# The first pass over eight experts written out instead of looped, on three engines

### Which function is being tuned?

```python
def swiglu(x, w_gate_up, w_down):
    gu = x @ w_gate_up
    g, u = jnp.split(gu, 2, axis=-1)
    return (jax.nn.silu(g) * u) @ w_down

def moe_swiglu(x, w_router, w_gate_up, w_down):
    logits = (x @ w_router).astype(jnp.float32)
    top_vals, top_idx = lax.top_k(logits, TOP_K)
    gates = jax.nn.softmax(top_vals, axis=-1)
    combine = jnp.sum(jax.nn.one_hot(top_idx, N_EXPERTS, dtype=jnp.float32)
                      * gates[..., None], axis=-2).astype(x.dtype)
    out = jnp.zeros_like(x)
    for e in range(N_EXPERTS):
        out = out + combine[..., e:e + 1] * swiglu(x, w_gate_up[e], w_down[e])
    return out
```

### Which lines change?

For the first pass (`experts(False)`, on each of the three engines) the six experts of the loop are written out one after the other, with `it` the constant 0, so that their waits and the columns of the routing tables are constants. The second pass keeps its loop. The loop of SyncE that issues the loads is as it was.

```diff
@@ -718,9 +718,13 @@ (ScalarE)
-                with act.Fori(0, EXPERTS // 2 - 1) as it:
-                    for p in range(2):
-                        expert(it, e0 + p, False)
+                if second:
+                    with act.Fori(0, EXPERTS // 2 - 1) as it:
+                        for p in range(2):
+                            expert(it, e0 + p, False)
+                else:
+                    for e in range(EXPERTS - 2):
+                        expert(0, e, False)
                 expert(0, e0 + EXPERTS - 2, False)
                 expert(0, e0 + EXPERTS - 1, True)
@@ -1143,9 +1147,13 @@ (VectorE: the same edit, dve for act)
...
@@ -1565,9 +1573,13 @@ (TensorE)
-                with pe.Fori(0, EXPERTS // 2 - 1) as it:
-                    for p in range(2):
-                        expert(it, e0 + p, False)
+                if second:
+                    with pe.Fori(0, EXPERTS // 2 - 1) as it:
+                        for p in range(2):
+                            expert(it, e0 + p, False)
+                else:
+                    for e in range(EXPERTS - 2):
+                        expert(0, e, False)
                 expert(0, e0 + EXPERTS - 2, False)
                 expert(0, e0 + EXPERTS - 1, True)
```

More of the change, by code:

```diff
@@ L1145, in experts @@
                 lo_moe(0, m0 + AHEAD + 4)
-                with dve.Fori(0, EXPERTS // 2 - 1) as it:
-                    for p in range(2):
-                        expert(it, e0 + p, False)
+                if second:
+                    with dve.Fori(0, EXPERTS // 2 - 1) as it:
+                        for p in range(2):
[3 more added lines that the diff above has]
+                        expert(0, e, False)
                 expert(0, e0 + EXPERTS - 2, False)
```

### What does the profiler show before the change?

One profiled execution on the slowest core, in us unless ns is written; L12 is line 12 of the kernel. 1 busy time (PEld: TensorE's weight loads), 2 busy tenths in 40 slices (PEclk: granted clock), 3 DMA queues, 4 the chain that ended last, 5 costly groups with the idle time before them and its releaser, 6 DMA issues.

```text
span 1345.5 us, 17748 instructions
## 1 busy us (share of the span) xinstructions
PE 1276.4 (95%) x6104; PEld 1053.8 (78%) x6104; DVE 968.8 (72%) x1167; ACT 848.1 (63%) x964; POOL 214.6 (16%) x94
## 2 busy tenths in 40 slices
PE   7998999999999889999998999999999999999994
PEld 6787788888787677888886888887788888888883
DVE  5686543333533647889888789989789989989984
ACT  5456554444556646767776667767577777677773
POOL 5561355555434010000000000000000000000000
PEclk9999999999999998999999999999999999999997
DMA  9351345555351057989989789989789989989941
GB/s 365 133 183 68 115 168 188 188 187 189 127 186 65 32 229 299 365 317 357 371 319 355 282 319 369 357 315 371 283 314 371 344 327 369 345 334 369 356 183 49
DMA packets 49489, 351.94 MB, mean 262 GB/s; under 512 B 5872, under 2 KB 6144, under 8 KB 7040
## 3 DMA queue, kind: packets, MB, share of 16 engines
q1 hardware_dynamic: 49376, 350.80, 69.9%
q10 hardware_dynamic: 32, 0.02, 0.0%
HBM read 349.73 MB, written 1.05 MB: 261 GB/s over the span
## 4 chain that ended last, share of the span: by engine, by line
PE 83%; DVE 7%; ACT 4%; issue 4%; DMA 1%; DVEq 0%; SPq 0%; ACTq 0%
PE ps L1218 25%; PE ps L1220 25%; PE ps L1219 25%; PE ps L1472 2%; DVE w_lo L1028 2%; PE ps L1496 1%; ACT w_hi L649 1%; DVE x_lo L1055 1%; DVE scratch L913 1%; ACT scratch L575 1%; ACT w_hi L433 1%; DMA raw<-pre_stream 1%; PE ps L1337 1%; PE ps L1300 1%; DVE x_lo L769 0%
## 5 line engine op out<-in xcount | busy, mean ns | idle before, releaser
L1028 DVE TENSOR_TENSOR w_lo<-raw,w_hi 128x2048 fp32r<-128x2048 f32 x261 | 596.4, 2289 | 73.5 <-ACT w_hi L649 67.7
L649 ACT ACTIVATE w_hi<-raw 128x2048 fp32r<-128x2048 f32 x261 | 499.3, 1918 | 43.0 <-PE ps L1220 43.0
L1218 PE MATMUL ps<-w_hi,x_hi 128*128 128x512 f32 x1152 | 462.0, 401 | 16.8 <-DVE w_lo L1028 15.7
L1220 PE MATMUL ps<-w_hi,x_lo 128*128 128x512 f32 x1152 | 451.5, 392 | 0.0
L1219 PE MATMUL ps<-w_lo,x_hi 128*128 128x512 f32 x1152 | 450.6, 391 | 0.0
L1218 PEld LDWEIGHTS ps<-w_hi,x_hi 128*128 128x128 f32 x1152 | 217.4, 189 | 61.5 <-DVE w_lo L1028 18.2
L742 DVE TENSOR_TENSOR w_lo<-raw,w_hi 128x1408 fp32r<-128x1408 f32 (+3 forms) x73 | 128.9, 1769 | 183.4 <-ACT w_hi L433 183.4
L1220 PEld LDWEIGHTS ps<-w_hi,x_lo 128*128 128x128 f32 x1152 | 217.1, 188 | 46.6
L1219 PEld LDWEIGHTS ps<-w_lo,x_hi 128*128 128x128 f32 x1152 | 217.7, 189 | 41.9
L433 ACT ACTIVATE w_hi<-raw 128x2048 fp32r<-128x2048 f32 (+2 forms) x73 | 135.2, 1855 | 150.5 <-PE ps L1220 150.0
L1167 POOL TENSOR_TENSOR w_lo<-raw,w_hi 128x640 fp32r<-128x640 f32 (+2 forms) x70 | 184.9, 2642 | 263.5 <-ACT w_hi L433 263.4
(11 more groups left out here) (168 smaller groups left out, 833.7 us busy)
## 6 DMA issues: line engine op xcount, KB each, us to landing
raw<-moe_stream SPq DMA_DIRECT2D x264, 1024.0 KB, 6.2
raw<-pre_stream SPq DMA_DIRECT2D x67, 1024.0 KB, 5.0
h<-x SPq DMA_DIRECT2D x1, 1024.0 KB, 4.9
out<-xhat SPq DMA_DIRECT2D x2, 512.0 KB, 2.7
cst<-consts SPq DMA_DIRECT2D x1, 576.0 KB, 9.6
raw<-final_norm SPq DMA_DIRECT2D x1, 512.0 KB, 3.6
raw<-pre_stream SPq DMA_DIRECT2D x1, 288.0 KB, 6.7
cst<-consts SPq DMA_DIRECT2D x1, 64.0 KB, 1.9
```

Of the source, the lines that this page charges most:

```text
L649: nc.scalar.activation(w_hi[:, (PRE + m) % SPLIT, :], raw_at(s, UNIT), ACT.Copy).then_inc(hi_made, 1)
L1028: nc.vector.tensor_tensor(w_lo[:, i, :], raw_at(s, UNIT), w_hi[:, i, :].bitcast(F32), ALU.subtract).then_inc(lo_made_dve, 1)
L1218: pe.matmul(dst, xh, wh, start=first, stop=False)
L1220: return pe.matmul(dst, xl, wh, start=False, stop=last)
```

### What were the times without the change?

| what | value |
|---|---|
| time, median of 3 runs | 1349.59 us (1349.47 to 1350.8) |
| the profiled execution: its own time, its span | 1347.25 us, 1345.5 us |
| TensorE matmul (PE) busy | 1276.4 us, 95% of the span |
| VectorE (DVE), ScalarE (ACT) busy | 968.8 us (72%), 848.1 us (63%) |
| DMA, mean over the span | 262 GB/s |
| chain of waits: PE's share | 83% |

### What was expected?

TensorE sets the pace in the experts, busy 99.0 of 99.8 us; removing its two jumps saves 7.8 + 6.9 = 14.7 us, taking 1349.6 to 1334.9 us. Predicted 1335 us, between 1331 and 1341 us.

### What happened to the run time?

Run time went down by 1.0%.

| | before | after |
|---|---|---|
| time, median of 5 runs | 1349.47 us | 1335.36 us (1334.53 to 1335.68) |
| ratio to before, 95% interval | | 0.9895 [0.9881, 0.991] |
| the profiled execution: its own time, its span | 1347.25 us, 1345.5 us | 1335.43 us, 1333.6 us |

What follows compares the result with a forecast made beforehand.

Steps and rivals of the forecast that it cites:

- The sum: The two stretches with a jump back, beyond 99.8 us each: 7.8 + 6.9 = 14.7 us, all on the end-setting path.
- VectorE's low part: Unit 7 of the expert by the code; the trace blames it for TensorE's 4.91 us wait, the prediction does not.
- an earlier unit: Unit 5 of the expert, which TensorE needs at the first jump, where VectorE's low part is unit 7.
- the gap: TensorE's 4.91 us idle before its matmul at 736.92 us, taken to be the jump on its own queue.
- the slow clock: Matmuls after each jump at the lower clock, granted 0.97 and 0.98 over the two stretches: the rest of the loss.
- The prediction's rival: Longer code stalls while fetched: three stalls of 7.3 us replace two, 1357 us; chance of slower 0.02.
- the weights fall behind: Claimed not to happen: DMA engines move 348 GB/s at share 0.92, so the ring can follow without the two pauses.

### Why was the prediction right?

- **The cause of the gain.** TensorE jumped back twice to the start of a loop whose body holds two experts, 932 matmuls with their weight loads. The two jumps cost 7.8 and 6.8 us, all on the path that sets the end. Written out on TensorE alone, the kernel takes 1334.26 us against 1349.71 us before; written out on ScalarE and VectorE alone, 1349.7 us. So TensorE's part of the edit is the whole gain, and the other two parts are worth nothing measurable.
- **The sum.** The prediction took the gain to be what the two stretches with a jump, from one gather of tokens to the next, took beyond the others: 107.59 and 106.65 us against 99.8. It put this at 14.7 us (14.64 before rounding) and the time at 1335 us. After the change all six stretches take 99.75 to 99.83 us, the gain between the first and the last gather is 14.71 us, and the time is 1335.36 us.
- **Against the trace's own attribution.** The trace of the kernel before named VectorE's low part as what ended TensorE's wait. The prediction set that aside, since by the code TensorE needs an earlier unit at that point, and took the gap for the jump. The runs bear it out: with VectorE written out and TensorE in its loop the gap is still there, 5.96 us at the first jump and 5.14 us at the second (where the trace names VectorE again). And in the kernel after, TensorE begins the same matmul at 734.97 us, while that low part is done only at 739.94 us.
- **What a jump is made of.** At the first one TensorE paused for 5.07 us more than in straight code, and its next fourteen matmuls and transposes took 5.56 us instead of 2.89 us, at a granted clock of 0.50, the 1.2 GHz level. At the second the pause was 5.44 us, and the next fourteen took 4.30 us instead of 2.90 us, at a mean granted clock of 0.67. So the slow clock is one third of the loss at the first jump and one fifth at the second.
- **It is the distance that costs.** In the written-out kernel, a loop of three transposes put at the same two places, with two jumps back in each, adds 0.78 and 0.74 us with the transposes counted in. A loop whose body is 200 transposes jumps back without a gap; one of 800 stops TensorE for 1.42 and then 2.05 us. In the kernel before, an instruction packet is moved in the first pause, as the DMA queues of the stretch from 733.5 to 734.5 us show (packets, MB, share of 16 engines):

```profile
q8 instruction: 1, 0.02, 5.9%
```

  It belongs to TensorE's jump: from 722 to 745 us, around the first jump, three packets move on this queue in the kernel before and three where TensorE alone keeps its loop, but one where ScalarE and VectorE alone keep theirs and one where all are written out. That TensorE waits for these packets is inferred from their number and time; no row names such a wait.

  The Trainium skill, "Runtime: NRT & Kernel Launch", section "Instruction fetch mechanics", says that an engine reads instructions ahead in sequence in blocks of 16 KiB, and that a jump taken to a target outside the two blocks at hand must wait for a DMA to bring it. The traces agree: the packet is 0.02 MB, and near targets cost next to nothing where far ones cost 3.5 us and more.
- **What did not happen.** The prediction's rival was that the longer code would stall as it is fetched, three times, for 1357 us. The instruction queues moved 1.09 MB where the loop had 1.12 MB, and no stretch of the six is longer than 99.83 us. Nor did the weights fall behind without the two pauses: the DMA share stays at 0.91 to 0.92. And 762 fewer instructions (by the code, the register arithmetic of the waits went with the loop) changed no stretch without a jump, as the sum had assumed: 99.73 to 99.86 us before, 99.75 to 99.83 us after.
- **What the prediction left unsaid.** It did not ask whether the jumps of ScalarE and VectorE would come to light once TensorE no longer stopped. They do not: at the first jump, with TensorE alone written out, VectorE runs on through its jump without idle time, and ScalarE is idle for 2.10 us there, 1.95 us without the jump, waiting for TensorE in both.

### What carries over to other kernels?

Price a loop by comparing a stretch of work that holds its jump back with one that does not, on the engine that sets the pace; the jump shows as extra time with the same number of matmuls, and the trace can file it under whichever wait happened to end last, as it did here for a low part of VectorE. Here it was enough to write out the long loop on that engine alone: the engines with slack hid their jumps, and a loop with a body of 200 transposes needed nothing. After a pause count the slow clock too; here it added about a half of the pause's length at one jump and a quarter at the other.

### What did the runs show of the hardware that was not expected?

A jump back over 1600 instructions (800 transposes with their weight loads) with the DMA engines almost idle (share 0.03) stopped TensorE in two steps, 1.42 us, seven transposes, and 2.05 us, with an instruction packet in the stretch from 1272 to 1273 us and one from 1275 to 1276 us; in the kernel before, with the DMA engines at 0.92 around the first jump, it was one pause at each jump, 4.91 and 5.29 us, and 5.96 and 5.14 us in the kernel with TensorE's loop alone. Two instruction blocks that arrive one after the other would look like this, but no run shows where the block borders lie. The transfer of a packet was not slower under load: 5.9% of sixteen engines for 1 us is 0.94 us at the first jump of the kernel before, and the two packets with the DMA engines idle took 5.8% and 6.6%, 0.93 and 1.06 us. So the load of the DMA engines did not lengthen the transfer; what makes the pause longer in the kernel stays open. The length from which a jump costs lies somewhere between 400 and 1600 instructions, and was not narrowed further.
